# An eight-core transformer layer with a product-key expert layer: the first gather, smaller sum tables, and one instruction per expert number

## The edit

The first expert of pair 0 (the sum of the two best keys) is written and gathered on its own, ahead of the table; the waits of the gathers follow (step 0, then steps 1 to 7, then eights). The table of sums is 8 x 8 for the first eight experts; for the next eight 16 more sums are added, 80 in all. Expert numbers are held in a table beside the sums, and one DVE instruction per expert (comparison, product, sum over the row) picks each. Pair 0's queries, transposes and scores are made per half, as jobs of their own. The keys of pair 0 are loaded ahead of the output weights into a place of their own; the others are loaded where all were before. The constant iota grows from 16 to 80 columns.

```diff
+GRID = 8
+CANDS = GRID * GRID + 2 * (TOPK - GRID)
...
-ROUTING = (("q", 0), ("qT", 0), ("sc", 0), ("x1", 0), ("x1", 1), ("q", 1), ("q", 2), ("q", 3), ("qT", 1), ("sc", 1), ("qT", 2), ("sc", 2),
+ROUTING = (("q0", 0), ("qT0", 0), ("q0", 1), ("sc0", 0), ("qT0", 1), ("sc0", 1), ("x1", 0), ("x1", 1), ("q", 1), ("q", 2), ("q", 3), ("qT", 1), ("sc", 1), ("qT", 2), ("sc", 2),
            ("qT", 3), ("sc", 3))
...
             load_w("VCDV")
+            load(keys_0[:, :, :], keys[:, 0:4, :], keys_0_loaded)
             load(w_out_sb, w_out, w_out_loaded)
...
             produced(sp, ("out",))
-            load(keys_sb, keys, keys_loaded)
+            load(keys_sb[:, 4:2 * PH, :], keys[:, 4:2 * PH, :], keys_loaded)
...
+            def queries_0(ps, z, chunks):
+                for c in chunks:
+                    evacuated(pe, ("x1T", c // 4))
+                    for half in range(2):
+                        last = nc.tensor.matmul(ps[CHUNK * half:CHUNK * (half + 1), 0:P], x1T[:, c, :],
+                                                wq_sb[:, 0, c, half, z * P:(z + 1) * P],
+                                                start=(c == 0), stop=(c == DC - 1))
+                return last
+            def transposed_queries_0(z):
+                ps = open_job(("qT0", z))
+                evacuated(pe, ("q0", z))
+                close(nc.tensor.transpose(ps[:, 0:P], q_tok[:, 0, z * P:(z + 1) * P], ident))
+            def key_scores_0(z):
+                ps = open_job(("sc0", z))
+                pe.wait_ge(keys_0_loaded, 16)
+                evacuated(pe, ("qT0", z))
+                for half in range(2):
+                    own = slice(CHUNK * half, CHUNK * (half + 1))
+                    last = nc.tensor.matmul(ps[own, 0:NKEYS], q_sb[:, 0, z, own], keys_0[:, 2 * half + z, :],
+                                            start=True, stop=True)
+                close(last)
...
+            pe.wait_ge(wq_loaded[0], 16)
+            close(queries_0(ps, 0, range(DC)))
+            ps = reserve(("q0", 1))
+            queries_0(ps, 1, range(DC // 2))
+            transposed_queries_0(0)
+            ps = open_job(("q0", 1))
+            close(queries_0(ps, 1, range(DC // 2, DC)))
+            key_scores_0(0)
+            transposed_queries_0(1)
+            key_scores_0(1)
+            for what, hp in ROUTING[6:]:
...
-            queries(0)
-            transposed_queries(0)
+            for z in range(2):
+                evac(("q0", z), q_tok[:, 0, z * P:(z + 1) * P], bank(("q0", z))[:, 0:P])
+                evac(("qT0", z), q_sb[:, 0, z, :], bank(("qT0", z))[:, 0:P])
             for half in range(2):
...
...
+            def first_eight(hp, z, scores):
+                values = top_v[:, hp, z, 0:GRID]
+                link(nc.vector.max(values, scores))
+                return nc.vector.max_index(top_i[:, hp, z, 0:GRID], values, scores)
+            def without_first_eight(hp, z, scores):
+                return nc.vector.match_replace(work[:, z * NKEYS:(z + 1) * NKEYS], top_v[:, hp, z, 0:GRID], scores, LOWEST)
+            def next_eight(hp):
+                for z in range(2):
+                    last = nc.vector.max(top_v[:, hp, z, GRID:TOPK], work[:, z * NKEYS:(z + 1) * NKEYS])
                 link(last)
...
+                for z in range(2):
+                    last = nc.vector.max_index(top_i[:, hp, z, GRID:TOPK], top_v[:, hp, z, GRID:TOPK],
+                                               work[:, z * NKEYS:(z + 1) * NKEYS])
                 link(last)
-                for values, indices, _, scratch in rows:
-                    last = nc.vector.max_index(indices[:, 8:16], values[:, 8:16], scratch)
+            def numbered(out, of_z0, of_z1):
+                return nc.vector.scalar_tensor_tensor(out=out, in0=of_z0, scalar=float(NKEYS), in1=of_z1,
+                                                      op0=ALU.mult, op1=ALU.add)
+            experts_found = [0]
+            def experts_at(hp, ks, n):
...
+                link(nc.vector.tensor_copy(pos_f[:, ks], pos[:, hp, ks]))
+                for k in range(ks.start, ks.stop):
+                    last = nc.vector.scalar_tensor_tensor(out=chosen[:, k - ks.start, 0:n], in0=iota[:, 0:n], scalar=pos_f[:, k:k + 1],
+                                                          in1=cand_expert[:, 0:n], op0=ALU.is_equal, op1=ALU.mult,
+                                                          accum_out=expert_f[:, k:k + 1])
                 link(last)
...
+                nc.vector.tensor_copy(expert[:, hp * TOPK + ks.start:hp * TOPK + ks.stop], expert_f[:, ks])\
+                    .then_inc(expert_ready, 1)
                 experts_found[0] += 1
                 dve.wait_ge(expert_ready, experts_found[0])
+            def scores_of(hp, z):
+                if hp == 0:
+                    return bank(("sc0", z))[:, 0:NKEYS]
+                return bank(("sc", hp))[:, z * NKEYS:(z + 1) * NKEYS]
+            def first_expert():
+                produced(dve, ("sc0", 0))
+                first_eight(0, 0, scores_of(0, 0))
+                evac_done(without_first_eight(0, 0, scores_of(0, 0)))
+                produced(dve, ("sc0", 1))
+                link(first_eight(0, 1, scores_of(0, 1)))
+                numbered(expert[:, 0:1], top_i[:, 0, 0, 0:1], top_i[:, 0, 1, 0:1]).then_inc(expert_ready, 1)
+                experts_found[0] += 1
+                evac_done(without_first_eight(0, 1, scores_of(0, 1)))
             def route(hp):
...
+                if hp == 0:
+                    first_expert()
+                    evacuated(dve, ("sc0", 1))
+                else:
+                    produced(dve, ("sc", hp))
+                    for z in range(2):
+                        first_eight(hp, z, scores_of(hp, z))
+                        last = without_first_eight(hp, z, scores_of(hp, z))
+                    evac_done(last)
+                    evacuated(dve, ("sc", hp))
+                square = [P, GRID, GRID]
+                rest = [P, TOPK - GRID]
+                n = GRID * GRID
+                link(nc.vector.tensor_tensor(cand[:, 0:n].rearrange("p (a b) -> p a b", a=GRID),
+                                             top_v[:, hp, 0, 0:GRID].unsqueeze(2).to_broadcast(square),
+                                             top_v[:, hp, 1, 0:GRID].unsqueeze(1).to_broadcast(square), ALU.add))
+                nc.vector.max(best[:, hp, 0:8], cand[:, 0:n])
+                link(numbered(cand_expert[:, 0:n].rearrange("p (a b) -> p a b", a=GRID),
+                              top_i[:, hp, 0, 0:GRID].unsqueeze(2).to_broadcast(square),
+                              top_i[:, hp, 1, 0:GRID].unsqueeze(1).to_broadcast(square)))
+                link(nc.vector.max_index(pos[:, hp, 0:8], best[:, hp, 0:8], cand[:, 0:n]))
+                experts_at(hp, slice(1 if hp == 0 else 0, 8), n)
+                next_eight(hp)
+                nc.vector.tensor_scalar(cand[:, n:n + 8], top_v[:, hp, 1, GRID:TOPK], top_v[:, hp, 0, 0:1], None, ALU.add)
+                nc.vector.tensor_scalar(cand[:, n + 8:CANDS], top_v[:, hp, 0, GRID:TOPK], top_v[:, hp, 1, 0:1], None, ALU.add)
+                numbered(cand_expert[:, n:n + 8], top_i[:, hp, 0, 0:1].to_broadcast(rest), top_i[:, hp, 1, GRID:TOPK])
+                link(numbered(cand_expert[:, n + 8:CANDS], top_i[:, hp, 0, GRID:TOPK],
+                              top_i[:, hp, 1, 0:1].to_broadcast(rest)))
+                link(nc.vector.match_replace(cand_left, best[:, hp, 0:8], cand, LOWEST))
+                link(nc.vector.max(best[:, hp, 8:TOPK], cand_left))
                 nc.vector.tensor_scalar(gate[:, hp, :], best[:, hp, :], best[:, hp, 0:1], None, ALU.subtract)\
                     .then_inc(gate_in, 1)
-                experts_at(hp, slice(8, TOPK))
+                link(nc.vector.max_index(pos[:, hp, 8:TOPK], best[:, hp, 8:TOPK], cand_left))
+                experts_at(hp, slice(8, TOPK), CANDS)
...
             for s in range(STEPS):
-                if s % 8 == 0:
-                    pool.wait_ge(expert_ready, s // 8 + 1)
+                if s == 0:
+                    pool.wait_ge(expert_ready, 1)
+                elif s == 1 or s % 8 == 0:
```

More of the change, by code:

```diff
@@ L59 @@
 FAR_CHUNKS = REL_FAR // CHUNK
+GRID = 8
+CANDS = GRID * GRID + 2 * (TOPK - GRID)
 EARLY = (("ident", P), ("ln_in_gT", DC), ("ln_in_bT", DC), ("pool_scale", 2), ("sinks", 2), ("pool_lin", 2 * DH),
-         ("sgu_b", 2 * CHUNK), ("iota", TOPK))
+         ("sgu_b", 2 * CHUNK), ("iota", CANDS))
 LATE = (("inv_count", 2 * CHUNK), ("alibi", 2 * P), ("sgu_mask", CHUNK), ("has_previous", 1), ("key_mask", CORES),
@@ L109, in psum_jobs @@
                  (("out",), "dve"), (("x1T", 0), "act"), (("x1T", 1), "dve")])
-    jobs.extend([((what, hp), "dve" if what == "sc" else "act") for what, hp in ROUTING])
+    jobs.extend([((what, hp), "dve" if what in ("sc", "sc0") else "act") for what, hp in ROUTING])
     jobs.extend([(("ln2", i), "dve") for i in range(2)])
```

(54 more changed lines are left out.)

## The computation

```python
def peer_ffn(x, w_q, sub_keys, expert_u, expert_v):
    ...
    q = (xt @ w_q).reshape(n_tok, PEER_HEADS, 2, D_SUBKEY)
    sc = jnp.einsum('thzd,hznd->thzn', q, sub_keys).astype(jnp.float32)
    top_v, top_i = lax.top_k(sc, PEER_TOPK)
    cand_s = top_v[:, :, 0, :, None] + top_v[:, :, 1, None, :]
    cand_i = top_i[:, :, 0, :, None] * N_KEYS + top_i[:, :, 1, None, :]
    ...
    best_s, pos = lax.top_k(cand_s, PEER_TOPK)
    e_idx = jnp.take_along_axis(cand_i, pos, axis=-1)
    gate = jax.nn.softmax(best_s, axis=-1).astype(x.dtype)
    ...
        hidden = jnp.einsum('pd,pkd->pk', xb, expert_u[idx])
        act = jax.nn.gelu(hidden.astype(jnp.float32), approximate=False).astype(xb.dtype)
        return jnp.einsum('pk,pkd->pd', g * act, expert_v[idx])
```

## Baseline

| what | value |
|---|---|
| time, median of 3 runs | 315.51 us (315.33 to 317.44) |
| the profiled execution: its own time | 314.83 us |
| its span, slowest core (core 7) | 313.0 us (311.1 to 313.0 over the cores) |
| PE, DVE, POOL, ACT busy | 66%, 55%, 26%, 16% |
| HBM read | 92.03 MB, 295 GB/s over the span |
| gathers (q0) | 67.11 MB in 9216 packets, 64.1% of the queues' span |
| gather, issue to landing | 20.2 us median |
| chain that ended last | DMA 32%, PE 32%, DVE 17%, POOL 7%, issue 6% |

### Its profile

How to read it: one execution, slowest core, us unless ns; L and a number is a source line. 1 busy time by engine, 2 the same in 40 slices (tenths; PEclk the granted TensorE clock), 3 DMA queues, 4 the chain that set the end, 5 groups by cost and what they waited for, 6 DMA issues and landing times.

```text
span 313.0 us, 2590 instructions; the slowest of 8 cores (311.1 to 313.0 us)
## 1 busy us (share of the span) xinstructions
PE 208.0 (66%) x867; PEld 85.6 (27%) x867; DVE 172.5 (55%) x445; ACT 50.6 (16%) x145; POOL 82.1 (26%) x84
## 2 busy tenths in 40 slices
PE   8699999999887367645606735632745766565761
PEld 8388448586754221101001101000100110101010
DVE  2483000740375298864698745598865555555544
ACT  1443000660120321100211100012100000000020
POOL 0101100400006302864212852220764232321000
PEclk9579999999999655985555995555895555555555
DMA  7999999980745999999999999999999999999941
GB/s 200 310 329 330 342 331 316 328 305 0 242 163 150 270 330 334 310 312 334 337 341 336 342 316 347 338 344 334 341 329 318 345 338 334 332 339 342 333 159 34
DMA packets 11845, 92.46 MB, mean 295 GB/s; under 512 B 1332, under 2 KB 1460, under 8 KB 2232
## 3 DMA queue, kind: packets, MB, share of 16 engines
q0 software_dynamic: 9216, 67.11, 64.1%
q1 hardware_dynamic: 2388, 24.82, 24.4%
q10 hardware_dynamic: 228, 0.36, 0.5%
HBM read 92.03 MB, written 0.26 MB: 295 GB/s over the span
## 4 chain that ended last, share of the span: by engine, by line
DMA 32%; PE 32%; DVE 17%; POOL 7%; issue 6%; another core or an unknown queue 3%; ACT 1%; POOLq 0%; DVEq 0%
DMA w_place<-in_experts,expert 32%; POOL w_place L1044 7%; PE psum L608 7%; PE psum L394 7%; PE psum L401 6%; PE psum L531 2%; PE psum L407 2%; PE psum L443 2%; DVE o_place L882 1%; PE psum L384 1%; PE psum L575 1%; DVE o_place L905 1%; DVE o_place L907 1%; DVE key_of L908 1%
## 5 line engine op out<-in xcount | busy, mean ns | idle before, releaser
L608 PE MATMUL psum<-w_place,diag 128*64 128x512 f32 x256 | 106.3, 934 | 84.5 <-DVE diag L954 84.5
L1044 POOL DMA_INDIRECT w_place<-in_experts,expert x64 | 74.6, 1165 | 147.9 <-PE psum L608 107.2
L944 DVE SCALAR_TENSOR_TENSOR o_place<-w_place,x 128x1024 f32<-128x1024 f32 x64 | 78.3, 1223 | 45.6 <-DMA w_place<-in_experts,expert 45.5
L608 PEld LDWEIGHTS psum<-w_place,diag 128*64 128x64 f32 x256 | 17.0, 184 | 173.7 <-DVE diag L954 173.7
L706 ACT ACTIVATE active<-hidden 128x1 f32<-128x1 f32 x64 | 13.0, 203 | 152.1 <-DVE o_place L944 152.1
L954 DVE TENSOR_SCALAR diag<-ident,active,gate 128x64 f32<-128x64 f32 x64 | 27.9, 436 | 17.4 <-ACT active L706 17.4
L394 PE MATMUL psum<-w_place,x_place 128*128 128x256 f32 (+1 forms) x80 | 21.0, 420 | 0.0
L401 PE MATMUL psum<-x_place,w_place 128*128 128x128 f32 (+1 forms) x80 | 19.7, 403 | 0.0
L394 PEld LDWEIGHTS psum<-w_place,x_place 128*128 128x128 f32 x80 | 15.9, 203 | 4.1 <-issue 0.2
L575 PE MATMUL psum<-q_place,o_place 128*64 128x256 f32 x128 | 14.3, 380 | 0.5 <-DVE o_place L872 0.5
L401 PEld LDWEIGHTS psum<-x_place,w_place 128*128 128x128 f32 x80 | 11.4, 191 | 7.3 <-issue 7.3
(11 more groups left out here) (143 smaller groups left out, 172.3 us busy)
## 6 DMA issues: line engine op xcount, KB each, us to landing
q_place<-in_wq SPq DMA_DIRECT2D x4, 2048.0 KB, 47.8
o_place<-in_w_out SPq DMA_DIRECT2D x1, 4096.0 KB, 45.4
w_place<-in_w_in SPq DMA_DIRECT2D x1, 3072.0 KB, 24.4
w_place<-in_w_in SPq DMA_DIRECT2D x2, 1536.0 KB, 31.6
q_place<-in_x_rolled SPq DMA_DIRECT2D x4, 512.0 KB, 9.0
w_place<-in_w_in SPq DMA_DIRECT2D x2, 1024.0 KB, 12.5
x_place<-in_keys SPq DMA_DIRECT2D x1, 1024.0 KB, 6.0
w_place<-in_experts,expert POOLq DMA_INDIRECT x64, 20.2
```

The source lines that it names most:

```text
L608: last = nc.tensor.matmul(y_ps[CHUNK * half:CHUNK * (half + 1), :], diag[:, s % DIAGS, :], ring[:, s % RING, D + half * 512:D + (half + 1) ...
L944: nc.vector.scalar_tensor_tensor(out=products[:, s % 2, :], in0=ring[:, s % RING, 0:D], scalar=1.0, in1=x1[:, :], op0=ALU.mult, op1=ALU.mu ...
L1044: nc.gpsimd.indirect_dma_start(out=ring[:, s % RING, :], out_offset=None, in_=experts, in_offset=bass.IndirectOffsetOnAxis(ap=expert[:, s: ...
```

## Measured

Change in run time: -0.45%.

| | before | after |
|---|---|---|
| time, median of 8 runs | 316.18 us | 314.50 us |
| ratio after/before, 95% interval | | 0.9955 (0.9935 to 0.9975) |
| profiled execution: its own time, span of the slowest core | 314.83, 313.0 us (core 7) | 315.89, 314.1 us (core 3) |
| spans of the cores in it | 311.1 to 313.0 | 305.7 to 314.1 |
| DVE instructions, busy | 445, 172.5 us | 548, 173.8 us |

The account below looks back on a forecast made before the run. It took the stream of 64 gathers of 1 MB as the bound, set by first gather and first refill. The gather's 6.2 us lead counted only as far as the refill moved, likely 2 us: 313.5 us, range 310.0 to 317.0.

Parts of the forecast that it names:

- First gather near 89.0, the next seven near 92.1: First routing by halves: first gather 6.2 us earlier than 95.18, the other seven from near 92.1 as the first megabyte is through.
- The gain is kept only as far as the first refill moves: Gather stream: could run 6.2 us ahead, but only if the first refill, at 122.36 and hanging on the second routing, moves equally.
- The eight slots last just until the first refill, so it has almost no slack: Ring of slots before the first refill: DMA share dips only to 0.88 at 125 to 127 us, so almost no slack.
- The second routing shortens by 0.6 us net: Second routing, 10.1 us before: saves about 2.0 us in its first half, gives 1.4 us back in the second.
- Part of the stall before the second routing may vanish, and the refill gains 2 us: Second routing's scores, ready at 104.04, taken at 107.11: part of this stall may vanish; likely first refill gain 2 us.
- the forecast's worst case: With gathers in flight from 91 us, PE and DVE stall in queries or first routing; second routing 3 us later, 318 us.

Follow-up runs that it names:

- without the lone gather: The changed kernel with the first gather also waiting for the second to eighth expert numbers; 313.41 and 314.02 us against 313.32 before on that chip.
- joined queries: The changed kernel with the queries of pairs 2 and 3 as one job of 512-column matmuls instead of two of 256; 311.75 us, 0.9943.

## Afterwards

### Why the prediction was right, and where it was not

The measured outcome is a gain of 0.45% (ratio 0.9955, 0.9935 to 0.9975), 314.50 us where 313.5 was forecast and 316.18 measured before. Its cause: the first gather moved 4 to 7 us earlier on every core, and nearly all of that was lost on the slowest core, because the first refill of the ring of eight slots (the ninth gather, which waits for the second pair's routing, the first dot and its matmuls) did not come earlier there. On the slowest core after, core 3, it came at 122.34 us, against 122.36 on the slowest core before, core 7, and the DMA queues stood dry from 119 to 125 us, at 4, 0 and 0 GB/s. With the second pair's scores put ahead of the third and fourth pair's queries, which moves the refill and not the first gather, the kernel took 308.84 us, 0.9837 of the kernel before on that chip; the same move made in the kernel before gave 0.9963. Both together show that the gate had changed from the first gather to the first refill. (In the kernel before, the move made the refill earlier on cores 4 to 7 alone, and they ended no earlier for it, 213.9 to 215.7 us behind the first gather.)

That the time came out 1 us from the forecast is in part luck. The forecast had the slowest core's first refill 2 us earlier; in the profiled pair it moved by 0.02 us, and no trace shows where the 1.7 us between the medians come from.

Point by point:

- *First gather near 89.0, the next seven near 92.1.* Right: 87.5 to 89.8 and 90.8 to 93.0. DVE has the two halves of the scores at 86.60 and 88.03 on core 3, forecast 86.7 and 87.9.
- *The gain is kept only as far as the first refill moves.* Right, and the point on which all else hung. The refill hangs on the second routing, and that on PE's run of queries for the three later pairs.
- *The eight slots last just until the first refill, so it has almost no slack.* Right for the slowest core alone, whose page it was. Six of the eight cores had their refill at 114.8 to 116.5 before, and by the 191 us that the end came behind the refill after the change they had 4 to 6 us of slack. Cores 4 and 6, whose refill moved by -1.5 and +0.2 us, ended 5.0 and 3.4 us earlier; such slack can't be seen from one core.
- *The second routing shortens by 0.6 us net.* This is the step that failed. From its first maximum to the first dot it took 10.55 us before and 10.62 after. The first half fell from 6.9 to 5.0 us as forecast, but the second rose from 3.2 to 5.1, by 1.9 us where 1.4 was forecast. 1.2 us of the rise is the search for the next eight of each half of the scores, which moved there from the first half, and 0.9 us are the four small instructions that add 16 sums and 16 numbers, with the removal of the first eight from the 80. The rest, with the picking of the experts, took 3.1 us against 3.2: an accumulating instruction on 64 or 80 columns stands for 0.21 or 0.22 us, eight of them for 1.8 us. Two such instructions of the second half:

```profile
115.06 0.30 DVE L948 SCALAR_TENSOR_TENSOR o_place<-early,pos_f,o_place 128x80 f32<-128x80 f32 x1
115.28 0.08 DVE L948 DVE_READ_ACCUMULATOR o_place<-early,pos_f,o_place 128x1 f32 x1
```

 The Trainium skill ("VectorE: DVE Perf Modes", section on two Vector instructions with no wait between them) says that an operation with an accumulator output is two instructions. The trace agrees: each is followed by a read of 0.08 us.
- *Part of the stall before the second routing may vanish, and the refill gains 2 us.* Half happened. On cores 4 to 7 there was no stall after the change; cores 0 to 3, which had none before, now had it, 3.2 to 5.8 us long against 5.9 on the slowest core before, so the slowest refill gained nothing. This is the mechanism of the forecast's worst case (gathers in flight hold PE in its queries): it came true on half of the cores, and cost the slowest no more than the stall it had before, so it made the gain small and not a loss.

What the hold is, the delay that kept the slowest refill where it was: in the changed kernel ACT's copies of the queries of the second and third pair lay 7.8 to 10.6 us apart on four of the eight cores, and 3.45 us on the others. With the gathers kept back until the queries were done, the copies followed each other evenly on all eight cores and the kernel took 318.09 us (1.0114); but then DVE's second routing, now beside the gathers, was stretched on the same half of the chip, 11.4 to 14.2 us against 10.6 to 10.9. So gathers in flight are needed for the hold, and it is not PE's alone. How they do it is open, and issuing a gather was not separated from its traffic. 64 instead of 96 matmul instructions for the same columns gave 311.75 us against 312.26 for the change on the same chip, with intervals that overlap. Late weights are ruled out: the last query weights were through before 90 us on held core 3. The Trainium skill ("Runtime: NRT & Kernel Launch", section on instruction fetch mechanics) says that an engine's program is refilled in blocks of 16 KiB through a queue of its own. The trace has such packets (q8, 7 packets, 0.11 MB), but one fell at 98 to 99 us on held core 3, which resumed at 103.2, and one at 99 to 100 on core 5, which was not held; the fetch's time doesn't tell them apart.

### What to carry to other kernels

A ring that is filled early must also be drained early: ask for both gates, the first fill and the first release of a slot, and price a head start by the later of them. Look at every core, not only the slowest: slack that seems used up on one can be several us on the others, and a hold can pass from one half of the chip to the other, or from one engine to another. Where a long run of matmuls with a far deadline sits ahead of a short one with a near deadline on an in-order engine, put the short one first before starting more traffic beside it.

### What the runs showed of the hardware

- The results of PE's run of queries came late only while gathers were in flight, and on one half of the chip at a time: on cores 0 to 3 in the profile of the change, in those with the second pair's scores first (in the changed kernel and in the kernel before) and in that without the lone gather; on cores 4 to 7 in the profile of before, with joined queries and with the change profiled again. Counted at the start of the second routing, 3.2 to 5.8 us were lost on cores 0 to 3 of the change, and 0.4, 4.4, 1.3 and 5.9 us on cores 4 to 7 of before. The profile puts ACT's wait down to "remote" there (10.17 us on core 3).
- Where the gathers met DVE's routing, DVE was stretched on the same half: by 0.7 to 3.6 us with the gathers held back, by 0.7 to 2.5 us with the second pair's scores first.
- The same cores are those whose trace is thinner: it holds 2141 to 2158 semaphore events on cores 0 to 3 of the changed kernel and 2182 or 2183 on the others; in the kernel before 2146 to 2158 on cores 4 to 7 and 2173 to 2175 on the others; with the change profiled again 2148 to 2165 on cores 4 to 7 and 2182 or 2183 on cores 0 to 3. With the gathers held back, where DVE was stretched and the queries ran evenly, it is 2158 to 2167 on cores 0 to 3 and 2185 or 2186 on the others. Whether the recording takes part in the hold was not tried.
- The completions are later than the records of the matmuls: on core 3 of the change PE's records had reached the queries of pair 3 by 98.9 us, and ACT got pair 2's at 103.2. On core 7 of before PE's records show no gap at all, 96 matmuls in 10.58 us to 99.5, yet ACT got pair 3's queries at 102.57, due at 99.6 (3.45 us behind pair 2's at 96.12). The ends of matmuls are modelled, so the trace does not tell whether PE itself was late or the word that it had finished.

```profile
88.95 10.58 PE L575 MATMUL psum<-q_place,o_place 128*64 128x256 f32 x96
102.57 0.66 ACT L618 ACTIVATE o_place<-psum 128x256 f32<-128x256 f32 x2 [6.07 <-remote]
```
